# Down-projection of a gated FFN: two 128-row blocks through the contraction chunks together instead of one after the other

## The edit

The order of the down-projection's steps inside a half. Before: block by block, all 22 chunks of each. After: blocks 0 and 1 take turns through the chunks, then blocks 2 and 3. The number of matmuls, their operands, the two banks, the places of the other work in the list and all waits are as before; a unit is still given back at block 3's use of it.

```diff
     dense = [("up", jc, br, kc) for jc in range(NFC) for br in range(2) for kc in range(8)]
-    dense += [("down", half, kc, s) for half in range(2) for s in range(4) for kc in range(NFC)]
+    dense += [("down", half, kc, s) for half in range(2) for p in range(2) for kc in range(NFC) for s in (2 * p, 2 * p + 1)]
```

## The program it belongs to

```python
def conv_ffn(h, w_up, conv_w, conv_b, w_down):
    L = h.shape[1]
    a = h @ w_up                                   # (L, 2 * 2816)
    ap = jnp.pad(a, ((0, 0), (CONV_W - 1, 0), (0, 0)))
    c = ap[:, 0:L] * conv_w[0]
    for k in range(1, CONV_W):
        c = c + ap[:, k:k + L] * conv_w[k]
    c = c + conv_b
    gate, up = jnp.split(c, 2, axis=-1)
    return (jax.nn.silu(gate) * up) @ w_down       # (L, 2816) @ (2816, 1024)
...
t = token_mixer(h, ...)
h = layer_norm(ALPHA * h + t, ln1_g[i], ln1_b[i])
f = conv_ffn(h, w_ffn_up[i], ffn_conv_w[i], ffn_conv_b[i], w_ffn_down[i])
h = layer_norm(ALPHA * h + f, ln2_g[i], ln2_b[i])
```

## Where the time went without the edit

| | |
|---|---|
| times of three runs | 2549.72, 2836.04, 2850.26 us |
| the profiled execution's own time | 2571.09 us, span 2569.2 us, clock 0.946 to 0.955 on the cores |
| PE busy | 2251.0 us, 88% |
| DVE busy | 1674.5 us, 65% |
| ACT busy | 1311.1 us, 51% |
| chain that ended last | PE 65%, DVE 12%, DMA 10%, issue 6%, ACT 5% |
| L631 PE down-projection, x1408 | 496.3 us busy, idle before 26.3 us |
| L1137 DVE residual add, x64 | 682 ns each |
| L1048 DVE reciprocal, x64 | 3359 ns each |

### Profiler output for the unedited kernel

One profiled execution on the slowest core, in us unless ns is written; L12 is line 12 of the kernel. 1 busy time (PEld: TensorE's weight loads), 2 busy tenths in 40 slices (PEclk: granted clock), 3 DMA queues, 4 the chain that ended last, 5 costly groups with the idle time before them and its releaser, 6 DMA issues.

```text
span 2569.2 us, 39233 instructions; the slowest of 8 cores (2527.7 to 2569.2 us)
## 1 busy us (share of the span) xinstructions
PE 2251.0 (88%) x11008; PEld 1019.0 (40%) x11008; DVE 1674.5 (65%) x2149; ACT 1311.1 (51%) x2018; POOL 549.2 (21%) x889
## 2 busy tenths in 40 slices
PE   2679887787699898999899898998989989899796
PEld 1234343333244444444344443444434444344342
DVE  6756577656686677677766676556754667424784
ACT  1432553225463556526673467825578446786150
POOL 3101361113411042112311142011420113100141
PEclk9779998899999999999999999999999999999898
DMA  8846697648947354564366353573535645254542
GB/s 193 211 89 172 104 183 160 194 136 182 249 146 227 120 182 134 162 210 135 128 167 221 126 177 100 159 238 115 185 91 160 207 138 177 72 133 129 182 152 80
DMA packets 133466, 406.14 MB, mean 158 GB/s; under 512 B 15708, under 2 KB 23132, under 8 KB 133228
## 3 DMA queue, kind: packets, MB, share of 16 engines
q1 hardware_dynamic: 97280, 280.01, 35.6%
q0 software_dynamic: 32352, 116.08, 19.5%
q10 hardware_dynamic: 3632, 7.56, 1.0%
HBM read 369.45 MB, written 75.76 MB: 173 GB/s over the span
## 4 chain that ended last, share of the span: by engine, by line
PE 65%; DVE 12%; DMA 10%; issue 6%; ACT 5%; POOL 2%; ACTq 0%; DVEq 0%; SPq 0%; POOLq 0%
PE ps L368 20%; PE ps L615 10%; PE ps L631 10%; PE ps L521 9%; PE ps L542 9%; DMA sb_wslot<-wts 6%; PE ps L588 4%; DVE sb_cc L1120 3%; DVE sb_cc L1123 3%; ACT sb_cc L827 2%; DMA sb_wslot<-wtb 2%; DVE sb_cn L1048 1%; DMA wtb<-sb_wslot 1%; PE ps L380 1%; POOL sb_cc L1302 1%
## 5 line engine op out<-in xcount | busy, mean ns | idle before, releaser
L787 ACT ACTIVATE sb_pt<-ps 128x1024 bf16<-128x1024 f32 x576 | 575.2, 1001 | 217.3 <-PE ps L521 207.2
L615 PE MATMUL ps<-sb_hTh,sb_wslot 128*128 128x512 bf16 x2816 | 626.1, 383 | 32.3 <-DMA sb_wslot<-wts 23.2
L631 PE MATMUL ps<-sb_wslot,sb_arena 128*128 128x512 bf16 x1408 | 496.3, 386 | 26.3 <-DMA sb_wslot<-wts 18.6
L368 PE MATMUL ps<-sb_hTx,sb_wslot 128*128 128x512 bf16 (+1 forms) x1664 | 408.6, 396 | 49.1 <-DMA sb_wslot<-wtb 26.2
L615 PEld LDWEIGHTS ps<-sb_hTh,sb_wslot 128*128 128x128 bf16 x2816 | 275.4, 99 | 373.9 <-issue 58.8
L1120 DVE SCALAR_TENSOR_TENSOR sb_cc<-ps,sb_consts,sb_cc 128x511 f32<-128x511 f32 x352 | 262.8, 746 | 172.3 <-ACT sb_cc L827 168.2
L521 PE MATMUL ps<-sb_qa,sb_kslot 96*128 96x512 bf16 x896 | 308.4, 389 | 14.6 <-ACT sb_pt L787 14.5
L1048 DVE RECIPROCAL sb_cn<-ps 64x512 f32<-64x512 f32 x64 | 215.0, 3359 | 155.7 <-PE ps L542 153.9
L542 PE MATMUL ps<-sb_pt,sb_kslot 128*128 128x512 bf16 x896 | 299.8, 381 | 0.0
L1123 DVE SCALAR_TENSOR_TENSOR sb_cc<-ps,sb_consts,sb_cc 128x510 f32<-128x510 f32 x352 | 263.5, 749 | 39.4 <-DVE sb_cc L1120 3.6
L827 ACT ACTIVATE sb_cc<-ps,sb_consts 128x512 f32<-128x512 f32 x352 | 267.8, 777 | 37.6 <-PE ps L615 37.2
(11 more groups left out here) (157 smaller groups left out, 2275.7 us busy)
## 6 DMA issues: line engine op xcount, KB each, us to landing
sb_wslot<-wtb SPq DMA_DIRECT2D x356, 512.0 KB, 4.1
sb_wslot<-wts POOLq DMA_DIRECT2D x76, 512.0 KB, 13.5
wtb<-sb_wslot SPq DMA_DIRECT2D x54, 512.0 KB, 10.0
sb_kslot<-kvv SPq DMA_DIRECT2D x96, 256.0 KB, 5.0
sb_kslot<-kvk SPq DMA_DIRECT2D x96, 192.0 KB, 3.9
out<-sb_htm POOLq DMA_DIRECT2D x32, 512.0 KB, 5.5
res<-sb_xr POOLq DMA_DIRECT2D x28, 512.0 KB, 4.4
sb_htm<-res POOLq DMA_DIRECT2D x28, 512.0 KB, 7.1
```

The source lines that it names most:

```text
L368: ins = pe.matmul(ps[b][0:lhsT(i).shape[1], 0:Tt], lhsT=lhsT(i), rhs=rhs(i), start=i == 0, stop=i == n - 1)
L615: ins = pe.matmul(ps[b][:, :], lhsT=wu[:, kc * 256 + br * 128:kc * 256 + (br + 1) * 128], rhs=hTh[:, kc * T:(kc + 1) * T], start=kc == 0, ...
L631: ins = pe.matmul(ps[b][:, :], lhsT=arena[:, kc * T + s * 128:kc * T + (s + 1) * 128], rhs=wd[kc // 4][:, (kc % 4) * 512:(kc % 4 + 1) * 51 ...
L787: act.activation(out=pt[k % NP][:, 0:W], in_=ps2[1 + k % 2][:, 0:W], func=AF.Exp, scale=ATTN_SCALE).then_inc(*S.up("act_exped", ("p", j, k)))
```

## Timing with the edit

Slower: a run takes 1.6% more time than it did.

The changed kernel takes 1.0158 times the kernel before, 95% interval 1.0124 to 1.0192. Executions that no lower clock disturbed took 2596.64 to 2600.82 us, against 2549.72, 2555.83 and 2571.09 us before. On the 2553 us that the prediction started from, 1.0158 is 2593 us, some 40 us more, where 12 us more had been forecast; all of the changed kernel's times lie above the forecast's upper end, 2592 us.

The account below looks back on a forecast made before the run. The prediction took TensorE to bound the down-projection. Gains of -15 us and costs of +40 us, +27 after a third was absorbed, gave +12 us on about 2553 us: 2565 us, range 2538 to 2592 us.

Parts of the forecast that it names:

- priced a stop as idle time alone: Down-projection: TensorE stops at each change of pair until VectorE has added the first bank, 0.68 us and hand-over, about 1 us.
- the first period's changes of pair: First down-projection: TensorE's stops where blocks 0 and 1 give way to 2 and 3 are absorbed by weight waits.
- TensorE bounds the down-projection: Down-projection: TensorE sets the time, with a matmul taking 0.22 us.
- 22 us of stops for 18 changes of pair: Down-projections of periods 1 to 6: each change of pair stops TensorE for 1.2 us, 22 us together.
- The last period: Last period's down-projection: stops at changes of pair cost 5 us, as the statistics also come between.
- a third of the costs, 13 us: Whole kernel: of +40 us of costs a third is absorbed by waits that exist anyway, leaving +27 us.
- 10 us for a wait behind the last head: Merge after seven periods: bank 6 is wanted right behind the last head's 4 us on VectorE, 1.5 us each.
- a gain of 8 us from weights that can be loaded earlier: First period: the wait for the sixth unit has 48 steps behind it instead of 68, winning 8 us.
- 3.5 us for blocks 2 and 3 arriving at once: Kernel's end: the 8.6 us from last add to last norm grow by about 3.5 us.
- strongest way to over 2% slower: All 21 changes and 7 merge starts meet a whole head end, 3 us each: +84 us, 2625 us; slower chance 0.06.
- the gains of 15 us: Down-projection: shorter waits for weights in the first and last periods and for the last product chunk, together -15 us.
- +27 for stops: Down-projections: stops at changes of pair, 22 us in periods 1 to 6 and 5 us in the last period.

## Review

### Why the prediction was wrong

The main cause. The change makes TensorE want a PSUM bank within a step of finishing it, where 22 steps lay between. A bank comes free when VectorE has added its block into the residual. In six of the eight periods, the second to the seventh, the place in the second half where blocks 0 and 1 end and 2 and 3 begin (the change of pair) falls where VectorE has begun the end of an attention head, 3.36 + 0.69 us, which stands ahead of an add that frees a bank. TensorE stops there for 1.9 to 3.9 us (twice in the second period), and mostly runs at a lower clock behind the stop. With these adds moved ahead of the head's end, on VectorE alone, the ratio to the kernel before fell from 1.0158 to 1.0085; with the two blocks 11 chunks apart, so that a bank has 11 steps to be freed, it was 0.9957. The steps of the prediction one by one, on core 3 where nothing else is said:

- It priced a stop as idle time alone, and so put the clock at nothing. This is the term that failed. The same matmuls of the down-projections kept TensorE busy for 828.5 us instead of 810.9: 17.5 us, nearly as much as the idle time that was added (19.6 us). The mean of the eight cores is 18.2 us, of which the granted clock accounts for 15.9. After a stop of 3.89 us, matmuls started 0.43 us apart instead of 0.22, the lower of the clock's two levels, 1.2 instead of 2.4 GHz. The Trainium skill, "TensorE: Matmul & The Clock Gate", section "What's actually happening", says that a gate sets this clock by how busy the engine has been recently. Its section "Wait — 56ns, not 53.3ns?" gives 426.7 and 215.7 ns from start to start at 512 columns for the two levels; the trace agrees.
- It held that the first period's changes of pair would be absorbed by its waits for weights, and put them at nothing. This failed too: they cost 2.13 and 7.43 us of waits for the add, 9.6 us.
- It held that TensorE bounds the down-projection. Right: TensorE was busy for 810.9 of its 883.9 us before, and the eight of them grew by 37.1 of the core's 38.6 us.
- It took 22 us of stops for 18 changes of pair in the second to seventh periods, at 1.2 us each. The sum came out right by luck: it was 22.7 us, but 20.3 of them are the six changes of pair in the second half (2.21 + 3.89, 3.89, 3.24, 2.80, 2.37 and 1.93 us), each behind a head's end, which the prediction had named but not counted for each. The last period had 6.2 us where 5 were taken.
- It assumed that a third of the costs, 13 us, would be absorbed by waits that exist anyway. In the down-projections of those six periods nothing was: they grew by 10.1, 5.2, 6.2, 6.3, 4.8 and 4.3 us, each by more than its own waits for the add (7.0, 5.0, 3.5, 2.8, 2.4 and 1.9 us). At the merges something was.
- At the merge's start it took 10 us for a wait behind the last head. The waits were larger, 18.8 us, but cost nothing net: the merges' waits for weights went from 26.1 to 0.3 us at the same time, and the stretches from one down-projection to the next up-projection became 9.6 us shorter in all. That the weights of the merge would also come sooner had been left out.
- In the first period it forecast a gain of 8 us from weights that can be loaded earlier. The waits for weights there did fall, by 12 us, but with the 9.6 us of new stops and the clock the down-projection came out only 0.8 us shorter. With the merge behind it (6.5 us) that is 7.3 us, near the forecast by luck of this core: over the eight cores the two together came out between 8.1 us shorter and 4.9 us longer, 2.6 us shorter in the mean.
- At the end of the kernel it took 3.5 us for blocks 2 and 3 arriving at once; 4.3 us were measured (17.0 to 21.3 us after TensorE's last matmul). It had tied them to the 8.6 us from the last add to the last norm, which stayed 8.6 us.
- Its strongest way to over 2% slower, +84 us, had every change of pair and every merge start behind a whole head's end. The mechanism is the one found, at six of the 21 changes of pair. Its 2625 us are not 2553 + 84 = 2637 us; they come out with the gains of 15 us and the 3.5 us at the end put in.

Set against each other in sum: the forecast +12 us is -15 for shorter waits, +27 for stops, +10 at the merges, +3.5 at the end and -13 absorbed. Measured were -19.0 us of waits for weights and products in the down-projections, +38.5 us of stops (22.7, 6.2 and 9.6), which gives the 19.6 us of idle time but for 0.1, then +17.5 us of busy time, -2.8 us over all that lies outside the down-projections, and +4.3 us at the end: +38.6 us.

The alternation of two blocks matmul by matmul costs little by itself: with all of it in place and the head's ends out of the way, the fourth to seventh down-projections together took 2.7 us more than before in the mean of the eight cores, and the variant with half of its steps alternating was faster than the kernel before. What is not settled by a run of its own is the 0.85% that remained with the adds moved. The traces place it: of 17.5 us that its eight down-projections took more than before in the mean, 13.2 lie in the first three, and 4.3 us more are at the kernel's end. That the wait for the add must be there was not put to a test. The Trainium skill, "PSUM — Partial Sum Buffer", section "Summary: rules for kernel authors", asks that PSUM be read, while a matmul runs, in a bank other than its own or at least another quadrant; every run here kept the wait.

### What to carry to other kernels

When an order of matmuls is changed, count for every PSUM bank the steps between its last matmul and its next first one, and lay beside them what stands ahead of the freeing instruction in the other engine's queue: an add of 0.7 us behind 4 us of other work needs about 5 us of distance, not 0.7. Price a stop of TensorE of 2 to 4 us as idle time and, as an estimate from this kernel, about as much again for the slower clock behind it: in the fourth to seventh down-projections of core 3, stops of 10.3 us came with 10.9 us more of busy time. Read such a sum on several cores: core 3's first period gained 7.3 us, the mean of the eight 2.6. To get the earlier release of weights without most of the stops, set the blocks apart by some chunks: a stagger of 11 of 22 turned +1.6% into -0.4%.

### What the runs showed of the hardware

Stops of the same length are not followed by the same clock. Timeline of core 3 of the changed kernel, at the start of two merges:

```profile
1069.61 3.11 PE L368 MATMUL ps<-sb_hTx,sb_wslot 128*128 128x512 bf16 x8 [2.60 <-DVE sb_htm L1137]
...
1374.86 1.89 PE L368 MATMUL ps<-sb_hTx,sb_wslot 128*128 128x512 bf16 x8 [2.60 <-DVE sb_htm L1137]
```

After 2.60 us of waiting, the same eight matmuls took 3.11 us in one period and 1.89 us in another; the granted clock over them was 0.58 and 1.00. What decides is not shown.

And of two loads of the same size, 512 KB, one took three times as long: in the chain of waits of core 5 the x block that GpSimd issued before six weight loads of the first down-projection took 7.09 us, the one that it issued behind them 21.11 us. That the six loads are the reason was not tested.

```profile
404.61 7.09 DMA sb_xr<-x
...
418.41 21.11 DMA sb_xr<-x
```
